# A third pair of weight buffers for the first panel of tile 1 in a diffusion trunk kernel

## The chip, the cores and the metric

The kernel runs on one core of a Trainium2 chip. The metric is the device time of one execution in microseconds. The engines named below are TensorE (PE; its weight loads are PEld), VectorE (DVE), ScalarE (ACT), GpSimd (POOL) and SyncE (SP), which issues the DMAs.

## The reference

Two layers of a trunk over 512 latent tokens (x) and 256 context tokens (ctx), 1024 channels wide, all in float32. What matters here is its beginning, the first half FFN with its modulation:

```python
mx = (silu(c) @ ada_w[i] + ada_b[i]).reshape(B, 1, 9, 1024)     # shift, scale, gate of three places
mc = (silu(c_ctx) @ ada_w[i] + ada_b[i]).reshape(9, 1024)
h = rms_norm(x, norm_g[i, 0]) * (1 + mx[:, :, 1]) + mx[:, :, 0]
u = h @ w_gu                                                    # 1024 -> 2 * 2816
x = x + 0.5 * mx[:, :, 2] * ((silu(u[..., :2816]) * u[..., 2816:]) @ w_down)
```

The context tokens take the same FFN with their own modulation. After it come a mixer (pooling and neighbourhood attention in layer 0, a gated recurrence in layer 1) and a second half FFN; then the same again for layer 1.

## The kernel before

Channels lie on the 128 partitions, the 768 tokens of x and ctx along the free axis. h is kept as eight channel tiles (k = 0 to 7). A matmul in full float32 precision is made of three passes: every operand is split into a high half (a copy to fp32r) and a low half (the operand less its high half), and the passes are w_hi by h_hi, w_hi by h_lo and w_lo by h_hi.

A weight panel is 1024 x 128: one panel of gate or of up columns. Panels are numbered through the whole kernel, 0 and 1 being gate and up of tile 0, 2 and 3 of tile 1. Three engines prepare a panel p, always in the pair of buffers p % 2:

- SyncE loads it into raw (load, line 531), after panel p-2 has been split (semaphore split_ready).
- ScalarE copies it to w_hi (high, line 808; the copy is line 820), after TensorE is done with panel p-2 (panel_used) and the load has landed (raw_landed). It raises hi_done.
- GpSimd subtracts, w_lo = raw - w_hi (low, lines 706 to 711), and raises split_ready, for which TensorE waits.

Each engine has one queue in a written order, and semaphores are the only link between them. The FFN goes over 11 tiles in each half: TensorE makes the gate panel in PSUM pair_a and the up panel in pair_b (tile, line 1793, with panel and k_tile at 1705 and 1696); ScalarE takes silu of pair_a into work_s (silu, line 822, the activation is line 827); VectorE multiplies it with pair_b into work_g (line 1173) and splits the product into the buffer region of g (lines 1176 and 1179). TensorE's next gate panel waits for the silu, its next up panel for the product. Between tiles VectorE also computes a modulation step on the side: sixteen instructions over ada_raw into ada_sums (lines 1129 and 1133), of which TensorE makes use (line 1784); the load of the next ada_raw is issued on SyncE when those sums are done.

The first tile is special. The first modulation is a product on TensorE (line 1932) with a matrix of 64 KB a partition, ada_first, that lies in the region of g, in four chunks; ScalarE copies each result (copy_ada0, line 965). TensorE turns them (line 1940), VectorE adds the bias (mods, line 1370) and forms mod_a (line 1377), and then makes the rows of h one by one with ScalarE: work_s or work_g = resid * mod_a * 1/rms (line 1273), h_hi by ScalarE (line 888), h_lo by VectorE (line 1284), first k = 0 to 3 and then k = 4 to 7, each for the first half of the tokens and then the second. TensorE's opening_panels does tile 0 in the same order, gate and up in turn: 96 matmuls of 384 columns. The panel's last gate matmul raises panel_used to 1, its last up matmul to 2.

After the opening, ScalarE's order is: high of panel 2, silu of tile 0, high of panel 3. A table load of ScalarE (1.28 us) stands before the silu.

Of the kernel before, what the change touches and what calls it, by code (L numbers as in the profile page):

```python
# [26 lines left out]
ALU = mybir.AluOpType  # L27
ACT = mybir.ActivationFunctionType
F32 = mybir.dt.float32
F32R = mybir.dt.float32r  # L30
# [3 lines left out]
P = 128  # L34
D = 1024
KD = D // P
# [7 lines left out]
KC = KF // 2  # L44
# [53 lines left out]
def trunk(nc, x, c, ctx_in, c_ctx, ada_w, ada_b, norm_g, w_gu, w_down, ab_in, ab_out, pool_w,  # L98
# [3 lines left out]
    stages, first, ktiles = [], {}, []  # L102
# [47 lines left out]
    with ExitStack() as stack:  # L150
        top = [16512]

        def at(name, shape, dt, where):
            return nc.alloc_sbuf_tensor_at(name, shape, dt, offset=where)

        def size(shape):
            n = 4
            for s in shape[1:]:
                n *= s
            return (n + 31) // 32 * 32  # L160

        def sb(name, shape, dt=F32):
            where = top[0]
            top[0] += size(shape)
            return at(name, shape, dt, where)

        def psum(name, shape):
            return stack.enter_context(nc.psum_tensor(name, shape, F32))

        def sem(name):  # L170
            return stack.enter_context(nc.semaphore(name))
# [3 lines left out]
        hh = sb("h_hi", [P, KD, T], F32R)  # L175
        hl = sb("h_lo", [P, KD, T], F32R)
# [3 lines left out]
        g_end = top[0]  # L180
        raw = sb("raw", [P, 2, KC * P])
        wh = sb("w_hi", [P, 2, KC * P], F32R)
        wl = sb("w_lo", [P, 2, KC * P], F32R)
# [27 lines left out]
        def alias(start, end):  # L211
            where = [start]

            def take(name, shape, dt=F32):
                a = where[0]
                where[0] += size(shape)
                assert where[0] <= end, (name, where[0], end)
                return at(name, shape, dt, a)

            return take  # L220
# [7 lines left out]
        cvec_pad = later("cvec_padded", [P, KD, QUAD])  # L228
        quads = later("quad_sums", [P, 3, 2])
        ada0 = alias(g_at, g_end)("ada_first", [P, KD, 2 * ADA0 * P])  # L230


        att = alias(g_at, g_end)
# [48 lines left out]
        pA = psum("pair_a", [P, 2 * 512])  # L282
# [5 lines left out]
        def tokens(ps, a, b):  # L288

            return ps[:, LEFT + a:LEFT + b]  # L290

        raw_landed = [sem("raw_landed0"), sem("raw_landed1")]
        hi_done = sem("hi_done")
        split_ready = sem("split_ready")
        panel_used = sem("panel_used")
# [183 lines left out]
        def keys_of(j):  # L479

            return NK + CTX if j < BLOCKS else CTX
# [204 lines left out]
        def _(pool):  # L686
# [26 lines left out]
            def pairs(p0, start, count, kt):  # L713
                with pool.Fori(start, count) as i:
                    for r in range(2):
                        low(i * 2 + (p0 + r), r, kt)

            def ffn(f):
                low(first[f"gu{f}0"], 0, KD)
                low(first[f"gu{f}0"] + 1, 1, KD)  # L720
                pairs(first[f"gu{f}0"], 1, KC, KD)
                pairs(first[f"dn{f}0"], 0, KD // 2, KC)
                pairs(first[f"gu{f}1"], 0, KC, KD)
                pairs(first[f"dn{f}1"], 0, KD // 2, KC)
# [80 lines left out]
        def _(act):  # L805
            chain = chained(act, act_step)

            def high(p, par=None):

                kt = KD  # L810
                if isinstance(p, int):
                    if p >= NPANELS:
                        return
                    par, kt = p % 2, ktiles[p]
                    land = 16 * (p // 2 + 1)
                    if p >= 2:

                        act.wait_ge(panel_used, p - 1)
                    act.wait_ge(raw_landed[par], land)
                nc.scalar.activation(wh[:, par, 0:kt * P], raw[:, par, 0:kt * P], ACT.Copy).then_inc(hi_done, 1)  # L820

            def silu(F, p):

                act.wait_ge(panel_used, p + 1)
                act.wait_ge(gate_up_done, F + 1)
                if f_width[0] == T:
                    nc.scalar.activation(sbuf[:, 0, :], tokens(pA, 0, T), ACT.Silu).then_inc(silu_done, 1)
                else:
                    nc.scalar.activation(sbuf[:, 0, 0:SEQ], pA[:, 0:SEQ], ACT.Silu).then_inc(silu_done, 1)
# [3 lines left out]
            def gate_up(f, h):  # L833
                f_width[0] = SEQ if f == 3 else T
                p0, F0 = first[f"gu{f}{h}"], GU_BEFORE[f, h]
                if p0 == 0:

                    for r in range(2):
                        act.wait_ge(panel_used, r + 1)
                        high(2 + r)  # L840
                        if r == 0:
                            silu(F0, p0)
                with act.Fori(int(p0 == 0), KC - 1) as i:
                    silu(i + F0, i * 2 + p0)
                    for r in range(2):

                        act.wait_ge(panel_used, i * 2 + (p0 + r + 1))
                        act.wait_ge(raw_landed[r], i * 16 + 16 * ((p0 + r) // 2 + 2))
                        high(None, r)
                silu(KC - 1 + F0, 2 * (KC - 1) + p0)  # L850
                high(p0 + 2 * KC)
                high(p0 + 2 * KC + 1)
# [109 lines left out]
            def copy_ada0(n, ps, c0):  # L962

                act.wait_ge(ada0_mm, n + 1)
                nc.scalar.activation(ada0_row[:, n, :], ps[:, c0:c0 + ADA0_W], ACT.Copy).then_inc(ada0_copied, 1)
# [8 lines left out]
            for half in range(2):  # L974
                for k in range(4):
                    high_rows("in", half, k)
                    if half == 1 and k == 1:
                        copy_ada0(3, pC, 512)
                if half == 0:
                    copy_ada0(2, pB, 512)  # L980
            act.wait_ge(coef_done, 2)
            for half in range(2):
                for k in range(4, KD):
# [22 lines left out]
            for s, (t, j) in enumerate(STEPS):  # L1006
                W = keys_of(j)
# [680 lines left out]
        def _(pe):  # L1688
# [7 lines left out]
            def k_tile(ps, par, k, kt, hi, lo, W):  # L1696
                if W == SEQ:
                    return passes(ps[:, 0:SEQ], par, k, hi[:, k, 0:SEQ], lo[:, k, 0:SEQ], k == 0, k == kt - 1)
                w1, w2 = wh[:, par, k * P:(k + 1) * P], wl[:, par, k * P:(k + 1) * P]
                for w, of, begins, ends in ((w1, hi, k == 0, False), (w1, lo, False, False), (w2, hi, False, k == kt - 1)):  # L1700
                    for a in (0, HALF):
                        last = nc.tensor.matmul(tokens(ps, a, a + HALF), w, of[:, k, a:a + HALF], start=begins, stop=ends)  # L1702
                return last

            def panel(ps, par, kt, hi, lo, W, each=None):

                for k in range(kt):
                    if each:
                        each(k)
                    last = k_tile(ps, par, k, kt, hi, lo, W)  # L1710
                last.then_inc(panel_used, 1)
# [76 lines left out]
            def gate_up(f, h, after):  # L1788
                W = SEQ if f == 3 else T
                p0, F0 = first[f"gu{f}{h}"], GU_BEFORE[f, h]  # L1790
                name = f"gu{f}{h}"
                q0 = ada_first.get(name)
                def tile(i, mid=None):

                    pe.wait_ge(split_ready, i * 2 + (p0 + 1))
                    pe.wait_ge(silu_done, i + (F0 + 1))
                    if h == 1:
                        pe.wait_ge(resid_done, UPD[f"dn{f}0"] + KD - 1)
                    panel(pA, 0, KD, hh, hl, W)
                    if mid is not None:  # L1800
                        begin_group(GROUP_OF[name])
                        use_ada(mid, name)

                    pe.wait_ge(split_ready, i * 2 + (p0 + 2))
                    pe.wait_ge(gate_up_done, i + (F0 + 1))
                    if h == 1:
                        pe.wait_ge(resid_done, UPD[f"dn{f}0"] + KD)
                    panel(pB, 1, KD, hh, hl, W)
                    if q0 is not None:
                        use_ada(i + q0, name)  # L1810

                start = 0
                if after is not None:

                    if after == "in":
                        opening_panels(modulation_ends)
                    else:
                        first_panels(p0, after, W, W)
                    start = 1
                    if q0 is not None:  # L1820
                        tile(1, q0)
                        start = 2
                with pe.Fori(start, KC) as i:
                    tile(i)
# [309 lines left out]
            for r in range(2):  # L2134
                k = KR - 1
# [43 lines left out]
```

## Time and profile before

| what | us |
|---|---|
| median of 3 runs (lowest to highest) | 2823.81 (2822.62 to 2825.4) |
| the profiled execution | 2823.51 |
| its span, first to last instruction | 2821.7 |
| TensorE matmuls busy | 2680.0 |
| VectorE busy | 1472.0 |
| GpSimd busy | 886.7 |
| ScalarE busy | 771.8 |
| granted TensorE clock, mean over the span | 0.976 |

The profile names groups of instructions by line, engine, operation and tile; an idle time is put down to the instruction that ended it, after "<-". Times of a timeline count from the span's start. A granted clock of 1.00 is 2.4 GHz, 0.50 is 1.2 GHz. Matmuls overlap in the records: one of 384 columns lasts 0.33 us there, and the next starts about 0.17 us after it.

### The profile page before, as it was taken

The page shows a single profiled execution, that of the slowest core. Times are in us where ns is not written, and L with a number is a line of the kernel's source. Part 1 is how long each engine was busy: PE and PEld are TensorE (multiplying, and loading weights), DVE is VectorE, ACT ScalarE, POOL GpSimd, SP SyncE. Part 2 cuts the span into 40 slices and gives each one's busy share as a digit, 9 for nine tenths or more (in the row PEclk, how much of TensorE's full clock was granted, in tenths as well). Part 3 has the DMA queues.
Part 4 walks back from the last instruction along what each step waited for, and adds up shares of the span by engine and source line. Part 5 has one row for each costly group of instructions (what it writes and reads, how often), then busy time and mean ns, then how long its engine had stood idle before and what let it go on. Part 6 is the DMA issues. An engine that isn't in the chain of part 4 may idle for free.

```text
span 2821.7 us, 40060 instructions
## 1 busy us (share of the span) xinstructions
PE 2680.0 (95%) x15151; PEld 2494.0 (88%) x15151; DVE 1472.0 (52%) x2479; ACT 771.8 (27%) x1044; POOL 886.7 (31%) x367
## 2 busy tenths in 40 slices
PE   6999999999989899999999999999998887899998
PEld 4999999999958899999998999999987775778887
DVE  6666466665373766556656234322258886532233
ACT  4111122222173322111123221111235664332222
POOL 1322232222332232322231333222324443344442
PEclk8999999999999999999999999999999998999999
DMA  6443334423301244334431223222211112233332
GB/s 211 132 126 116 95 121 128 125 73 79 105 24 30 75 136 125 110 101 128 127 113 56 65 61 114 70 62 66 73 37 56 52 52 60 68 97 98 89 105 81
DMA packets 413089, 256.87 MB, mean 91 GB/s; under 512 B 6653, under 2 KB 405846, under 8 KB 413014
## 3 DMA queue, kind: packets, MB, share of 16 engines
q1 hardware_dynamic: 413014, 255.87, 30.3%
q8 instruction: 46, 0.75, 0.1%
q14 instruction: 29, 0.24, 0.0%
HBM read 252.70 MB, written 4.25 MB: 91 GB/s over the span
## 4 chain that ended last, share of the span: by engine, by line
PE 63%; issue 19%; DVE 8%; POOL 5%; ACT 4%; DMA 0%; SPq 0%; POOLq 0%; DVEq 0%; ACTq 0%
PE pair_b L1702 29%; PE pair_a L1702 28%; POOL w_lo L710 5%; DVE ada_sums L1133 1%; DVE decay L1662 1%; DVE decay L1660 1%; PE pair_c L1784 1%; DVE h_lo L1284 1%; DVE gate_i L1656 1%; DVE root L1654 1%; ACT root L1073 1%; ACT decay L1071 1%; PE pair_c L2038 1%; PE pair_r L2056 1%; PE pair_a L1692 1%
## 5 line engine op out<-in xcount | busy, mean ns | idle before, releaser
L710 POOL TENSOR_TENSOR w_lo<-raw,w_hi 128x1024 fp32r<-128x1024 f32 (+3 forms) x302 | 818.5, 2711 | 1733.0 <-ACT w_hi L820 1733.0
L820 ACT ACTIVATE w_hi<-raw 128x1024 fp32r<-128x1024 f32 (+3 forms) x302 | 337.2, 1117 | 1216.5 <-PE pair_b L1702 661.2
L1173 DVE TENSOR_TENSOR work_g<-work_s,pair_b 128x768 f32<-128x768 f32 (+1 forms) x88 | 78.1, 888 | 660.0 <-PE pair_b L1702 499.4
L1133 DVE SCALAR_TENSOR_TENSOR ada_sums<-ada_raw,cvec,ada_sums 128x256 f32<-128x256 f32 x896 | 394.8, 514 | 0.0
L1702 PE MATMUL pair_a<-h_hi,w_hi 128*128 128x384 f32 x1312 | 342.1, 342 | 18.1 <-POOL w_lo L710 17.9
L1702 PE MATMUL pair_a<-h_lo,w_hi 128*128 128x384 f32 x1312 | 335.9, 337 | 0.0
L1702 PE MATMUL pair_a<-h_hi,w_lo 128*128 128x384 f32 x1312 | 335.0, 336 | 0.0
L1702 PE MATMUL pair_b<-h_hi,w_hi 128*128 128x384 f32 x1168 | 296.8, 335 | 0.0
L1702 PE MATMUL pair_b<-h_hi,w_lo 128*128 128x384 f32 x1168 | 296.6, 334 | 0.0
L1702 PE MATMUL pair_b<-h_lo,w_hi 128*128 128x384 f32 x1168 | 296.4, 334 | 0.0
L1702 PEld LDWEIGHTS pair_a<-h_hi,w_hi 128*128 128x128 f32 x1312 | 235.8, 190 | 30.4 <-issue 17.3
L1702 PEld LDWEIGHTS pair_a<-h_lo,w_hi 128*128 128x128 f32 x1312 | 239.4, 190 | 0.0
L1702 PEld LDWEIGHTS pair_a<-h_hi,w_lo 128*128 128x128 f32 x1312 | 238.7, 189 | 0.0
L1702 PEld LDWEIGHTS pair_b<-h_hi,w_hi 128*128 128x128 f32 x1168 | 210.8, 188 | 0.4 <-issue 0.4
L1702 PEld LDWEIGHTS pair_b<-h_lo,w_hi 128*128 128x128 f32 x1168 | 210.9, 188 | 0.0
L1702 PEld LDWEIGHTS pair_b<-h_hi,w_lo 128*128 128x128 f32 x1168 | 210.9, 188 | 0.0
L1202 DVE SCALAR_TENSOR_TENSOR resid<-pair_b,mod_g,resid 128x512 f32<-128x512 f32 (+3 forms) x74 | 42.2, 602 | 310.2 <-PE pair_b L1702 241.0
L1179 DVE TENSOR_TENSOR g_lo<-work_g,g_hi 128x768 f32 (+1 forms) x88 | 165.1, 1876 | 10.8
L1692 PE MATMUL pair_b<-h_hi,w_hi 128*128 128x512 f32 (+3 forms) x352 | 139.3, 396 | 32.1 <-DVE gelu L1641 31.9
L1176 DVE CAST g_hi<-work_g 128x768 f32 (+1 forms) x88 | 155.6, 1768 | 12.6 <-DVE work_g L1173 0.2
L1693 PE MATMUL pair_b<-h_lo,w_hi 128*128 128x512 f32 (+3 forms) x352 | 136.8, 389 | 0.0
L1694 PE MATMUL pair_b<-h_hi,w_lo 128*128 128x512 f32 (+3 forms) x352 | 136.2, 387 | 0.0
(290 smaller groups left out, 4261.4 us busy)
## 6 DMA issues: line engine op xcount, KB each, us to landing
raw<-in_ffn_w_gu_dram SPq DMA_DIRECT2D x176, 512.0 KB, 3.8
ada_raw<-in_ada_w_dram SPq DMA_DIRECT2D x64, 1024.0 KB, 5.1
raw<-in_ffn_w_down_dram SPq DMA_DIRECT2D x64, 704.0 KB, 4.6
raw<-in_rg_w_in_dram SPq DMA_DIRECT2D x20, 512.0 KB, 3.8
ada_first<-in_ada_w_dram SPq DMA_DIRECT2D x4, 2048.0 KB, 13.5
raw<-in_ab_w_in_dram SPq DMA_DIRECT2D x16, 512.0 KB, 4.0
raw<-in_rg_w_out_dram SPq DMA_DIRECT2D x8, 640.0 KB, 4.5
raw<-in_ab_w_out_dram SPq DMA_DIRECT2D x8, 512.0 KB, 4.2
```

The source lines that it names most:

```text
L710: nc.gpsimd.tensor_tensor(wl[:, par, 0:kt * P], raw[:, par, 0:kt * P], wh[:, par, 0:kt * P].bitcast(F32), ALU.subtract).then_inc(split_rea ...
L820: nc.scalar.activation(wh[:, par, 0:kt * P], raw[:, par, 0:kt * P], ACT.Copy).then_inc(hi_done, 1)
L1071: nc.scalar.activation(decay[d][:, :], gate_r[d][:, :], ACT.Exp, bias=rg_scale[:, m:m + 1], scale=rg_scale[:, m:m + 1])
L1133: step = nc.vector.scalar_tensor_tensor(out=sums[v], in0=tiles(k), scalar=c_k, in1=sums[v], op0=ALU.mult, op1=ALU.add)
L1173: nc.vector.tensor_tensor(gbuf[:, 0, 0:W], sbuf[:, 0, 0:W], up, ALU.mult)\
L1176: nc.vector.tensor_copy(gh[:, ds(i, 1), 0:W].rearrange("p o n -> p (o n)"), gbuf[:, 0, 0:W])\
L1179: nc.vector.tensor_tensor(gl[:, ds(i, 1), 0:W].rearrange("p o n -> p (o n)"), gbuf[:, 0, 0:W], gh[:, ds(i, 1), 0:W].rearrange("p o n -> p ...
L1202: return nc.vector.scalar_tensor_tensor(out=resid[:, k, a:b], in0=src, scalar=mod_g[:, SITE[name], k, v:v + 1], in1=resid[:, k, a:b], op0= ...
L1692: nc.tensor.matmul(dst, w1, hi, start=start, stop=False)
L1693: nc.tensor.matmul(dst, w1, lo, start=False, stop=False)
L1694: return nc.tensor.matmul(dst, w2, hi, start=False, stop=stop)
L1702: last = nc.tensor.matmul(tokens(ps, a, a + HALF), w, of[:, k, a:a + HALF], start=begins, stop=ends)
```

## The change

The end of the region of g, 8 KB a partition, gets two more buffers, third_w_hi and third_w_lo. It overlaps the last rows of ada_first and the low halves of the last g tiles. Panel 2, tile 1's gate panel, is split into them instead of into w_hi[0] and w_lo[0]. ScalarE makes its high half after the fourth modulation result and the first four rows of h, ahead of its wait for the second mod_a (coef_done); GpSimd makes the low half behind those of panels 0 and 1. Panel 3 is now split by hand in the same place of GpSimd's order, and its loop starts one tile later. In ScalarE's gate_up the silu of tile 0 comes first, then the high half of panel 3. TensorE's panel for tile 1 reads the new buffers (par None). The raw buffer of panel 2 is still raw[0], and SyncE's order is unchanged.

```diff
+        third = alias(g_end - 2 * size([P, KD * P]), g_end)
+        third_hi = third("third_w_hi", [P, KD * P], F32R)
+        third_lo = third("third_w_lo", [P, KD * P], F32R)
...
 (GpSimd, ffn)
                 low(first[f"gu{f}0"], 0, KD)
                 low(first[f"gu{f}0"] + 1, 1, KD)
-                pairs(first[f"gu{f}0"], 1, KC, KD)
+                if f == 0:
+                    pool.wait_ge(hi_done, 3)
+                    nc.gpsimd.tensor_tensor(third_lo[:, :], raw[:, 0, 0:KD * P], third_hi[:, :].bitcast(F32), ALU.subtract)\
+                        .then_inc(split_ready, 1)
+                    low(3, 1, KD)
+                pairs(first[f"gu{f}0"], 1 + int(f == 0), KC, KD)
...
 (ScalarE, gate_up)
                 if p0 == 0:
 
-                    for r in range(2):
-                        act.wait_ge(panel_used, r + 1)
-                        high(2 + r)
-                        if r == 0:
-                            silu(F0, p0)
+                    silu(F0, p0)
+                    act.wait_ge(panel_used, 2)
+                    high(3)
...
 (ScalarE, ahead of the first FFN)
                 if half == 0:
                     copy_ada0(2, pB, 512)
+            act.wait_ge(raw_landed[0], 32)
+            nc.scalar.activation(third_hi[:, :], raw[:, 0, 0:KD * P], ACT.Copy).then_inc(hi_done, 1)
             act.wait_ge(coef_done, 2)
...
 (TensorE, k_tile)
-                w1, w2 = wh[:, par, k * P:(k + 1) * P], wl[:, par, k * P:(k + 1) * P]
+                if par is None:
+                    w1, w2 = third_hi[:, k * P:(k + 1) * P], third_lo[:, k * P:(k + 1) * P]
+                else:
+                    w1, w2 = wh[:, par, k * P:(k + 1) * P], wl[:, par, k * P:(k + 1) * P]
...
 (TensorE, tile)
-                    panel(pA, 0, KD, hh, hl, W)
+                    panel(pA, None if isinstance(i, int) and p0 == 0 else 0, KD, hh, hl, W)
```

## Rows read from the trace of the kernel before

**Rows 1.** The page's table: busy us (share of the span) x instructions.
```profile
PE 2680.0 (95%) x15151; PEld 2494.0 (88%) x15151; DVE 1472.0 (52%) x2479; ACT 771.8 (27%) x1044; POOL 886.7 (31%) x367
```
**Rows 2.** Waits, 60 to 110 us: in total, times, longest.
```profile
PE pair_a L1702 <- POOL w_lo L710: 5.0, 1, 5.0
```
**Rows 3.** Chain of waits in order of time, 30 to 130 us: start, us, what.
```profile
32.99 2.35 POOL w_lo L710
...
65.94 5.83 POOL w_lo L710
...
71.82 10.63 PE pair_a L1702 x48
...
109.32 8.55 PE pair_a L1702 x48
```
**Rows 4.** Timeline of TensorE: start, us, engine line op, tiles [idle before <-releaser].
```profile
64.03 0.33 PE L1692 MATMUL pair_a<-h_hi,w_hi 128*128 128x384 f32 x1
...
66.46 0.34 PE L1694 MATMUL pair_b<-h_hi,w_lo 128*128 128x384 f32 x1
```
**Rows 5.** Timeline of ScalarE, 54 to 130 us.
```profile
53.41 1.12 ACT L888 ACTIVATE h_hi<-work_s,mods 128x384 fp32r<-128x384 f32 x2 [2.31 <-DVE work_s L1273]
...
64.80 1.06 ACT L820 ACTIVATE w_hi<-raw 128x1024 fp32r<-128x1024 f32 x1 [2.17 <-PE pair_a L1694]
65.88 1.28 ACT L827 ACT_TABLE_LOAD   x1
67.17 0.81 ACT L827 ACTIVATE work_s<-pair_a 128x768 f32<-128x768 f32 x1
```
**Rows 6.** Timeline of VectorE, 52 to 76 us.
```profile
52.16 0.24 DVE L1370 TENSOR_TENSOR mods<-pair_c,cols 128x8 f32<-128x8 f32 x2 [0.28 <-PE pair_c L1940]
...
52.44 0.24 DVE L1377 SCALAR_TENSOR_TENSOR mod_a<-mods,cols 128x4 f32<-128x4 f32 x2
...
62.66 0.75 DVE L1284 SCALAR_TENSOR_TENSOR h_lo<-work_g,mods,h_hi 128x128 fp32r<-128x128 f32 x2 [0.21 <-ACT h_hi L888]
...
63.94 5.63 DVE L1133 SCALAR_TENSOR_TENSOR ada_sums<-ada_raw,cvec,ada_sums 128x256 f32<-128x256 f32 x14
69.48 0.94 DVE L1173 TENSOR_TENSOR work_g<-work_s,pair_b 128x768 f32<-128x768 f32 x1
```
**Rows 7.** Stretches: us, PE, PEld, DVE, ACT, POOL busy (x), PEclk, DMA share, GB/s.
```profile
45.40:49.00 3.60, 3.60 (x18) 0.60 (x17) 2.50 (x8) 0.45 (x2) 0.00 (x0) 0.50 0.00 0
...
71.80:73.00 1.20, 1.18 (x4) 1.18 (x5) 1.08 (x2) 0.00 (x0) 1.20 (x1) 0.50 1.09 387
...
76.00:77.00 1.00, 1.00 (x7) 1.00 (x6) 0.00 (x0) 0.00 (x0) 0.00 (x0) 0.86 0.89 260
...
960.00:961.00 1.00, 0.92 (x3) 0.63 (x3) 1.00 (x5) 0.49 (x2) 0.00 (x0) 0.67 0.00 0
```
**Rows 8.** Timeline of all engines around 1530 us.
```profile
1528.88 3.25 POOL L710 TENSOR_TENSOR w_lo<-raw,w_hi 128x1024 fp32r<-128x1024 f32 x1 [5.20 <-ACT w_hi L820]
...
1530.35 2.20 DVE L1284 SCALAR_TENSOR_TENSOR h_lo<-work_s,mods,h_hi 128x384 fp32r<-128x384 f32 x1
...
1533.00 0.60 DVE L1284 SCALAR_TENSOR_TENSOR h_lo<-work_g,mods,h_hi 128x384 fp32r<-128x384 f32 x1
```
**Rows 9.** Timeline at 84 us; VectorE's group of 84.9 to 87.1 (busy us, mean ns).
```profile
84.40 2.59 POOL L710 TENSOR_TENSOR w_lo<-raw,w_hi 128x1024 fp32r<-128x1024 f32 x1 [9.98 <-ACT w_hi L820]
...
L1133 DVE SCALAR_TENSOR_TENSOR ada_sums<-ada_raw,cvec,ada_sums 128x256 f32<-128x256 f32 x1 | 2.6, 2621 | 0.0
```
**Rows 10.** Timeline of SyncE and VectorE: a load of ada_raw and its first use.
```profile
91.81 0.37 SPq L542 DMA_DIRECT2D ada_raw<-in_ada_w_dram  x1
...
97.07 0.18 DVE L1141 COPY row_hot<-one_hot 128x32 f32 x1 [0.76 <-DMA ada_raw<-in_ada_w_dram]
```
**Rows 11.** Timeline of ScalarE at 981 us: the load before a silu.
```profile
980.89 1.28 ACT L827 ACT_TABLE_LOAD   x1 [11.86 <-PE pair_a L1702]
```
**Rows 12.** Timeline of TensorE at 960 us.
```profile
960.08 0.50 PE L1692 MATMUL pair_a<-h_hi,w_hi 128*128 128x384 f32 x1 [0.52 <-DVE h_lo L1284]
```

## The prediction

> **What bounds the kernel now.** First the page's table of engines: TensorE's matmuls cover 95% of the span [rows 1], so a change saves time only where TensorE stands still or runs slowly. Next the waits from 60 to 110 us: the longest of TensorE is one of 5.0 us of the first matmul into pair_a at line 1702, for w_lo from GpSimd [rows 2]. Then the chain of waits in order of time: the subtraction that writes w_lo from 65.94 us on has 5.83 us on the chain, and tile 1's gate panel starts at 71.82 as it ends [rows 3]. TensorE's timeline gives the other end: 15 matmuls of the opening panels start from 64.03 to 66.46, one every 0.173 us, so the next could start at 66.63 [rows 4]. Last the clock by stretches: it fell from 2.4 to 1.2 GHz while TensorE stood (0.50 at 71.80 to 73.00) and came back between 76 and 77 (0.86) [rows 7]. So the panel's 48 matmuls took 10.63 us, where the same panel two tiles later took 8.55 [rows 3]: 2.08 us are the clock's.
>
> Why is w_lo late? Panel 2 shares w_hi[0] with panel 0. ScalarE can write it only when the opening gate panel is done, at 64.80, for 1.06 us; then a table load (1.28 us) and the silu (0.81) follow [rows 5]. GpSimd starts at 65.94, and its subtraction, 2.35 us where nothing disturbs it, takes 5.83 [rows 3], because VectorE is in its run of 14 ada sums from 63.94, each reading two SBUF operands, which ends at 69.57 [rows 6].
>
> **The change, part by part.**
>
> *The high half moves forward.* ScalarE's copy of panel 2 needs only the weights and the first modulation's matrix to be free. The matrix is free before it, since the copy stands behind copy_ada0(3) on ScalarE, which waits for the last matmul that reads the matrix. The weights: the DMA engines move 0 GB/s at 45.40 to 49.00 [rows 7], so they lie there. ScalarE is idle from 51.10 to 53.41, 53.41 less the idle of 2.31 [rows 5]; copies there start about 0.1 us ahead of the recorded end of the one before, so 51.02 to 52.08. The 1.06 us fit, h_hi of k=4 isn't delayed: cost nothing. Had the weights landed later, the high halves of h would queue behind the wait; the margin is over 2 us beyond 49.
>
> *The low half moves forward, beside VectorE's chain.* GpSimd has nothing to do there and starts 0.08 us after the copy (as 65.94 after 64.80 + 1.06 [rows 3, 5]), at 52.16, until 54.51. Nobody waits for the result itself before 66. But look at VectorE: at 52.16 two additions out of PSUM, at 52.44 the two small mod_a instructions, both operands in SBUF, then the rows of h, the last at 62.66 [rows 6]. All of it is one chain. What happens when a GpSimd subtraction is under way first: at 1528.88 one began, and the h_lo instruction at 1530.35 took 2.20 us instead of 0.60 [rows 8]; at 84.40 another, and one ada sum took 2.62 us, to 87.28, 0.29 after the subtraction's end at 86.99 [rows 9]. So an instruction held up ends as if it had begun about 0.17 us before the subtraction's end. Here the first mod_a would begin in effect at 54.51 - 0.17 = 54.34 instead of 52.44: **1.9 us** later, and with it the chain behind. The bounds of that delay are 0, if mod_a gets in first or GpSimd is the one that waits, as at 65.94, and 2.2 us, the ada sum's.
>
> A sentence of the Trainium skill bears on it (SBUF — State Buffer, "Who interferes with whom"): a VectorE instruction with two SBUF inputs contends with a GpSimd instruction that reads SBUF, and whichever of the two started first makes the other wait to its end. The rows at 1530 and 84 agree, and by that rule the delay here is the 1.9 us, since the subtraction starts 0.28 us ahead of mod_a; without it, it would be 0.
>
> *What TensorE sees of the 1.9 us.* The tightest need is k=7 of the second half: h_lo ends at 62.66 + 0.75 = 63.41, TensorE could start some 0.06 later, and starts at 64.03 [rows 4, 6]. The slack is 0.56, so 1.9 us of delay cost 1.34, and the matmul after a pause takes 0.11 longer in the pipeline: 1.45. (k=6 is ready one row earlier, so the pause comes in two pieces; about 0.9 and 0.4 us is my estimate.)
>
> *Tile 1 starts.* With w_lo there since 54.5, what is late next is the silu, which must empty pair_a. The gate panel's end is seen at 64.80 + 1.45 = 66.25; the table load isn't behind another instruction any more, but I let it start only after that wait: 66.25 + 1.28 + 0.01 + 0.81 = 68.35, TensorE at 68.40. The up panel's matmuls would allow 66.63 + 1.45 = 68.08; that is the bound if the table load runs before the wait. I take 68.40 as the nearest row of a silu after a wait has the load behind it, with 11.86 us of wait ahead of it [rows 11].
>
> *Gain at the start:* 71.82 - 68.40 = 3.42 us. *Gain of clock:* pauses of 0.9, 0.4 and 0.2 us instead of 5.0 leave it at 2.4 GHz, 2.08 us. *Sum: 5.50 us.* Between 0.0 and 2.2 us of chain delay it is from 6.96 (start at 64.80 + 1.28 + 0.01 + 0.81 + 0.04 = 66.94) to 5.2.
>
> *Panel 3.* It needs the end of the opening up panel and the silu: copy at about 68.3 to 69.4, GpSimd from 69.4. The ada sums of VectorE start 1.9 us late too and end at 71.5. If GpSimd is starved until then (as at 65.94) w_lo is there at 73.9, if it goes first at 71.8: TensorE wants it only at 68.40 + 8.55 = 76.95. Cost nothing, cover 3 us. The product work_g (0.94 us, [rows 6]) follows the sums and is done by 75 even in the slower case.
>
> *Transfers on SyncE.* Panel 4's load may be issued earlier (split_ready is 3 at 54.5), but it stands behind the load of ada_raw, which waits for VectorE's sums. That load goes at about 71.7. One issued at 91.81 was used at 97.07 [rows 10]: 5.3 us. So 77.0, needed at about 77.8, after the modulation matmuls that follow the gate panel. It just fits. From there on everything hangs on TensorE as before, and the gain is kept to the end.
>
> *Code:* the number of matmuls, copies, subtractions and bytes is the same. SBUF addresses cost nothing.
>
> **The time.** The profiled execution took 2823.5 us, 1.8 more than its span, and the median is 2823.8. 2823.8 - 5.5 = **2818.3**. 0.2% are 5.6 us, about what a measurement of this kernel can tell from no change: the forecast lies just at that line.
>
> **The rivals.**
>
> *A. Nothing is held up on VectorE.* mod_a gets in ahead, or the operands of these small instructions don't meet GpSimd's. For it: the subtraction and mod_a are only 0.28 us apart, and at 65.94 GpSimd was the loser. Against it: there VectorE's run was on already; here GpSimd comes first. Gain 4.88 + 2.08 = 6.96: 2816.8.
>
> *B. The second modulation load becomes late.* If low of panel 3 goes ahead of VectorE's sums, these end at 73.7 instead of 71.5; the ada_raw load lands at 79.2 rather than 77.0, 1.4 us after VectorE wants it, and the 6.2 us of sums are late at the end of the up panel by about as much. For it: the ada sum held up at 84.40. Against: 65.94 was the reverse. Gain 5.5 - 1.4 = 4.1: 2819.7. Together with a longer pause it ends at 2820.8.
>
> *C. The clock falls in the opening: the other side.* The short pauses of k=6 and k=7 come at the place where TensorE was otherwise steady. For it: at 960 to 961 the clock fell to 0.67 though the pause just ahead was 0.52 us [rows 7, 12]. Against: the pauses here are two, and all 15 matmuls up to 66.46 follow each other closely [rows 4]. At 1.2 GHz a matmul takes 0.32 (the 0.64 of a pair) and not 0.173. 15 matmuls of the opening and all 48 of tile 1 would cost 63 x 0.147 = 9.3 us instead of the 2.08 that the kernel before paid: 3.42 + 2.08 - 9.3 = -3.8, so 2827.6, slower than before. It decides from 5.50 / 0.147 = 37 slow matmuls on.
>
> *D. It doesn't do what it says:* the copy waits for something later and panel 2 starts as before, 2823.8. Only a late landing could do it, and the DMA engines were idle.
>
> **How the numbers follow.** The forecast 55%, A 25%, B (with longer pauses) 14%, C 4%, D 2%. The forecast's own spread is 2817.8 to 2818.9 (table load ahead of the wait or not, delay 1.7 to 2.2). The range from 2815.9, below A by the spread of medians, to 2820.8 takes in A, the forecast and B; it leaves out C and D and a few per cent of edges. Faster by over 0.2% is nearly all of A and under half of the forecast: 0.5. Within 0.2% the rest of the forecast, B, D and most of C: 0.47. Slower by over 0.2%, that is beyond 2829.4, only an extreme of C: 0.03.
>
> **What would show it.** The subtraction into third_lo near 52.2 for about 2.4 us, right or wrong beside a mod_a of about 2 us at 52.44; h_lo's last near 64.6 to 65.3; pauses in the opening matmuls before k=6 and k=7 with h_lo as their releaser; the panel into pair_a at line 1702 starting near 68.4, released by ScalarE's silu, in 8.55 us at a clock of 1.00. Wrong would be: a mod_a of 0.2 us (A), a wait of row_hot for the ada_raw DMA before tile 2 (B), a clock under 1.00 between 60 and 77 (C), or a start still released by GpSimd.

## The result, and the profile after

The changed kernel takes 2817.43 us (median of 16 runs, 2815.51 to 2819.49), the kernel before beside it 2823.73 us (16 runs). The ratio is 0.9976, 95% interval 0.9969 to 0.9983: 6.3 us faster, between 4.8 and 8.8. The prediction had 2818.3, 5.5 us faster. The profiled execution has a span of 2815.9 us; TensorE is busy for 2675.8 us, 4.2 less than in [rows 1].

The timeline of ScalarE in the changed kernel, against [rows 5] (start, us, engine, line, operation, tiles, and in brackets the idle time before it):

```profile
51.79 1.04 ACT L988 ACTIVATE third_w_hi<-raw 128x1024 fp32r<-128x1024 f32 x1
...
65.38 1.28 ACT L835 ACT_TABLE_LOAD   x1
67.03 0.81 ACT L835 ACTIVATE work_s<-pair_a 128x768 f32<-128x768 f32 x1 [0.36 <-PE pair_a L1702]
...
79.44 1.06 ACT L828 ACTIVATE w_hi<-raw 128x1024 fp32r<-128x1024 f32 x1 [1.11 <-DMA raw<-in_ffn_w_gu_dram]
```

The table load stands ahead of the wait for the gate panel: it ends at 66.66, and the wait of 0.36 us comes after it. The last row is panel 4's copy, which now waits for its load.

GpSimd and VectorE in the same kernel, against [rows 6]:

```profile
52.91 2.40 POOL L726 TENSOR_TENSOR third_w_lo<-raw,third_w_hi 128x1024 fp32r<-128x1024 f32 x1 [17.74 <-ACT third_w_hi L988]
70.29 4.27 POOL L713 TENSOR_TENSOR w_lo<-raw,w_hi 128x1024 fp32r<-128x1024 f32 x1 [14.98 <-ACT w_hi L828]
...
52.94 0.24 DVE L1378 TENSOR_TENSOR mods<-pair_c,cols 128x8 f32<-128x8 f32 x2 [0.27 <-PE pair_c L1951]
53.21 2.19 DVE L1385 SCALAR_TENSOR_TENSOR mod_a<-mods,cols 128x4 f32<-128x4 f32 x2
```

The subtraction runs from 52.91 to 55.31. The two mod_a instructions, 0.24 us in [rows 6], take 2.19 us and end just behind it. That is the price: 1.95 us of delay for VectorE's chain.

TensorE in the same kernel, against [rows 4]:

```profile
65.24 0.45 PE L1700 MATMUL pair_a<-h_hi,w_hi 128*128 128x384 f32 x1 [0.52 <-DVE h_lo L1292]
...
66.20 0.44 PE L1700 MATMUL pair_a<-h_hi,w_hi 128*128 128x384 f32 x1 [0.17 <-DVE h_lo L1292]
...
68.91 0.51 PE L1713 MATMUL pair_a<-h_hi,third_w_hi 128*128 128x384 f32 x2
```

The opening matmuls pause ahead of k=6 (0.52 us idle) and k=7 (0.17), for h_lo. Tile 1 follows the opening without a gap, at 68.91 instead of 71.82. The 5.0 us of [rows 2] are gone.

Two stretches of the changed kernel, against [rows 7] (PE, PEld, DVE, ACT, POOL busy, PEclk, DMA share, GB/s), show the clock at its upper level, 2.4 GHz, in the pauses and after them:

```profile
64.00:66.20 2.20, 1.52 (x7) 0.88 (x7) 1.99 (x8) 1.68 (x4) 0.00 (x0) 1.00 0.00 0
66.20:77.00 10.80, 10.80 (x62) 10.80 (x63) 9.58 (x20) 2.34 (x3) 4.27 (x1) 1.00 0.32 103
```

And the chain of waits in order of time, against [rows 3]:

```profile
69.07 8.32 PE pair_a L1713 x48
...
104.09 8.55 PE pair_a L1713 x48
```

The first row is tile 1's gate panel, 8.32 us instead of 10.63, though not quite comparable: where TensorE comes straight from other matmuls the chain counts 0.16 us of overlap to the one before. The second is tile 3's gate panel.

**How runs are compared below.** The start of the profile is not the same in every execution, so I measure from VectorE's mods instruction at the end of the first modulation (52.16 in [rows 6]): T1 to the start of tile 1's gate panel, T2 from there to tile 3's gate panel, after which all these kernels repeat the same tile every 17.2 us. Before: T1 = 71.82 - 52.16 = 19.66, T2 = 109.32 - 71.82 = 37.50, together 57.16. After: 15.97 and 35.18, together 51.15. So 3.69 us come from the earlier start, 2.32 from what follows, and the sum, 6.0, is the measured 6.3 within its interval. From tile 3's gate panel to the end of the span it is 2712.4 us before and 2711.8 after, and 2710.5 to 2714.5 in all the profiles below: what the change gains, it gains ahead of tile 3.

### The profile page after: what moved, and what is told of

Read it like the earlier page. It is cut to its first block, busy times and chain, and to the rows that moved or that the text cites. A ratio compares the mean times of both kernels' runs of the same rounds, so it can differ in the third digit from the quotient of the medians.

```text
span 2815.9 us, 40055 instructions
## 1 busy us (share of the span) xinstructions
PE 2675.8 (95%) x15151; PEld 2491.9 (88%) x15151; DVE 1472.2 (52%) x2479; ACT 771.5 (27%) x1044; POOL 884.1 (31%) x367
## 4 chain that ended last, share of the span: by engine, by line
PE 64%; issue 19%; DVE 8%; POOL 5%; ACT 4%; DMA 0%; SPq 0%; POOLq 0%; DVEq 0%; ACTq 0%
PE pair_b L1713 29%; PE pair_a L1713 28%; POOL w_lo L713 5%; DVE ada_sums L1141 1%; DVE h_lo L1292 1%; DVE decay L1670 1%; DVE decay L1668 1%; PE pair_c L1795 1%; PE pair_c L2049 1%; DVE gate_i L1664 1%; DVE root L1662 1%; ACT root L1081 1%; ACT decay L1079 1%; PE pair_a L1700 1%; PE pair_r L2067 1%
## 5 line engine op out<-in xcount | busy, mean ns | idle before, releaser
L1713 PE MATMUL pair_a<-h_hi,w_hi 128*128 128x384 f32 x1296 | 335.9, 340 | 12.2 <-POOL w_lo L713 12.1
```

## Experiments

My theory after the result: the early split gains what was forecast; its price is that GpSimd's subtraction holds up VectorE's mod_a; and the clock's 2.1 us are a gain of their own. The rivals: the mod_a row was chance or the pauses have another cause; the slow panel came from what ran beside it; part of the gain was the silu's new place.

| kernel | T1 | T2 | T1 + T2 less before | median us | before beside it | ratio, 95% interval |
|---|---|---|---|---|---|---|
| changed (first) | 15.97 | 35.18 | -6.0 | 2817.43 | 2823.73 | 0.9976 (0.9969 to 0.9983) |
| changed (again) | 15.46 | 35.18 | -6.5 | 2817.39 | 2824.56 | 0.9974 (0.9965 to 0.9983) |
| e1_early | 14.47 | 35.22 | -7.5 | 2816.20 | 2824.56 | 0.9971 (0.9961 to 0.9982) |
| e1_again | 14.47 | 35.36 | -7.3 | 2817.10 | 2823.54 | 0.9973 (0.9962 to 0.9983) |
| e2_late_low | 14.47 | 40.92 | -1.8 | 2821.11 | 2824.56 | 0.9988 (0.9979 to 0.9997) |
| e3_order | 19.67 | 37.77 | +0.3 | 2824.25 | 2823.54 | 1.0003 (0.9994 to 1.0012) |
| e4_warm | 19.71 | 35.49 | -2.0 | 2821.49 | 2824.56 | 0.9991 (0.9982 to 1.0000) |
| e5_pieces | 14.71 | 35.18 | -7.3 | 2816.88 | 2823.54 | 0.9973 (0.9963 to 0.9983) |
| e6_table | 16.43 | 35.46 | -5.3 | 2819.09 (one run) | 2823.54 | none |
| e7_loads | 14.47 | 36.62 | -6.1 | 2816.49 | 2824.00 | 0.9975 (0.9965 to 0.9986) |

**The changed kernel again.**

> The changed kernel once more, for the others of this call. 2817 to 2818 us. Theory: VectorE's first mod_a is held up by about 1.95 us by the subtraction into third_lo, and the opening matmuls pause before k=6 and k=7 of the second half. Rival: the mod_a of 2.19 us in the one profile was chance; then it takes 0.24 us here and there is no pause.

```profile
50.23 2.39 POOL L726 TENSOR_TENSOR third_w_lo<-raw,third_w_hi 128x1024 fp32r<-128x1024 f32 x1 [15.42 <-ACT third_w_hi L988]
...
50.76 0.24 DVE L1378 TENSOR_TENSOR mods<-pair_c,cols 128x8 f32<-128x8 f32 x2 [0.77 <-PE pair_c L1951]
51.03 1.68 DVE L1385 SCALAR_TENSOR_TENSOR mod_a<-mods,cols 128x4 f32<-128x4 f32 x2
```

In this timeline of GpSimd and VectorE mod_a comes 0.80 us after the subtraction, not 0.30, and takes 1.68 us, not 2.19: it ends at 52.71, 0.09 after the subtraction, as it ended 0.09 after it above. The delay isn't chance, and its size follows from how much of the subtraction is left. T1 is shorter by the same 0.51. Mods, with one operand in PSUM, is not held up: it began 0.53 us into the subtraction and took its 0.24 us.

**e1: the third pair split 5 us earlier.** third_hi moves to free memory behind ada_sums, third_lo to the last 4 KB of g, and ScalarE's copy stands ahead of copy_ada0(3):

```diff
+        third_hi = at("third_w_hi", [P, KD * P], F32R, top[0])
+        third_lo = at("third_w_lo", [P, KD * P], F32R, g_end - size([P, KD * P]))
...
                     if half == 1 and k == 1:
+                        act.wait_ge(raw_landed[0], 32)
+                        nc.scalar.activation(third_hi[:, :], raw[:, 0, 0:KD * P], ACT.Copy).then_inc(hi_done, 1)
                         copy_ada0(3, pC, 512)
```

> Third pair split 5 us earlier: ScalarE copies it in its idle time ahead of copy_ada0(3), so GpSimd subtracts while VectorE waits; third_hi lies in free memory behind ada_sums, third_lo keeps its place in g. Theory (the subtraction holds VectorE's two-operand instructions up, which costs 1.4 us of pauses in the opening): mod_a takes 0.24 us, no pause before k=6 and k=7, tile 1 starts 17.65 us after the first opening matmul instead of 19.07, time 1.4 us below the changed kernel. Rival (the pauses have another cause, such as the copy on ScalarE): pauses remain, same time as the changed kernel.

```profile
46.54 2.61 POOL L725 TENSOR_TENSOR third_w_lo<-raw,third_w_hi 128x1024 fp32r<-128x1024 f32 x1 [11.54 <-ACT third_w_hi L984]
...
51.19 0.24 DVE L1384 SCALAR_TENSOR_TENSOR mod_a<-mods,cols 128x4 f32<-128x4 f32 x2
...
65.38 0.51 PE L1712 MATMUL pair_a<-h_hi,third_w_hi 128*128 128x384 f32 x2
```

The same two rows in its timeline, and the start of tile 1: the subtraction ends at 49.15, mod_a takes 0.24 us again, TensorE's opening has no pause, and T1 is 14.47, 1.50 below the changed kernel. The pauses went with the early copy and subtraction together; e2 leaves the copy where it was and moves the subtraction alone. The expected lead of 1.4 us in the time is not established: 1.2 us below the changed kernel of the same call, with intervals that overlap widely.

> The kernel with the third pair split 5 us earlier once more, for a better interval. Theory: 7 to 8.5 us below the kernel before. Rival (its lead over the changed kernel was chance): 6 to 6.5 us below.

The second set gives 6.4 us below before, which the rival had, while its trace repeats T1 = 14.47 to the digit. The scatter of the whole-kernel time (2813.0 to 2820.1 here) is larger than 1.5 us; the last section says where it comes from. That e1 beats the changed kernel rests on the traces, not on the times.

**e2: the subtraction late.** In the changed kernel `pool.wait_ge(h_ready, 2 * KD)` ahead of it, nothing else.

> Third pair's high half as in the changed kernel, but GpSimd's subtraction waits until all sixteen rows of h are ready, when VectorE begins its ada sums. Theory (who starts first keeps the other out, and a run of two-operand instructions starves GpSimd to its end): VectorE's sums start about 0.1 us earlier than the subtraction, which takes 5.8 to 8.5 us; tile 1 starts at 71.5 to 72 with a cold clock, 2822 to 2824 us, nearly all of the gain lost. Rival (GpSimd gets the port at the first gap): subtraction 2.4 to 2.9 us, ready at 66, no pause in the opening, time 1.4 us below the changed kernel.

Both were wrong in part. Timeline of GpSimd, VectorE, SyncE, ScalarE and TensorE, rows picked:

```profile
64.30 2.45 POOL L727 TENSOR_TENSOR third_w_lo<-raw,third_w_hi 128x1024 fp32r<-128x1024 f32 x1 [29.36 <-DVE h_lo L1293]
68.74 2.41 POOL L713 TENSOR_TENSOR w_lo<-raw,w_hi 128x1024 fp32r<-128x1024 f32 x1 [1.99 <-ACT w_hi L829]
...
64.15 2.75 DVE L1138 TENSOR_SCALAR ada_sums<-ada_raw,cvec 128x256 f32<-128x256 f32 x2
66.82 7.78 DVE L1142 SCALAR_TENSOR_TENSOR ada_sums<-ada_raw,cvec,ada_sums 128x256 f32<-128x256 f32 x14
...
74.77 0.37 SPq L545 DMA_DIRECT2D ada_raw<-in_ada_w_dram  x1
75.71 1.27 SPq L538 DMA_DIRECT2D raw<-in_ffn_w_gu_dram  x2
...
82.82 1.06 ACT L829 ACTIVATE w_hi<-raw 128x1024 fp32r<-128x1024 f32 x1 [6.05 <-DMA raw<-in_ffn_w_gu_dram]
...
86.18 0.43 PE L1796 MATMUL pair_c<-ada_sums,row_hot 128*32 128x128 f32 x8 [1.24 <-DVE ada_sums L1142]
88.48 1.00 PE L1714 MATMUL pair_a<-h_hi,w_hi 128*128 128x384 f32 x2 [1.87 <-POOL w_lo L713]
```

GpSimd wasn't starved: both subtractions took 2.4 us and VectorE's sums the delay (2.75 us for two instructions that take 0.61, 7.78 for fourteen that take 5.63). Mod_a took 0.24 us with ScalarE's copy in its old place, and tile 1 started without a pause (T1 14.47, as in e1): the pauses come from the subtraction, not from the copy. But the sums ended at 74.60, so SyncE issued the ada_raw load only at 74.77; panel 4's load, written behind it, went at 75.71 or later and was waited for until 82.82; tile 2's gate panel waited for its w_lo and, with a clock that had fallen, took 11.12 us. T2 grew to 40.92. This is rival B of the prediction, with a longer arm than it had there: it named the late sums, and not the weights queued behind their load.

**e7: the same, with the loads in another order.** SyncE issues the loads of panels 4 and 5 ahead of the second ada_raw:

```diff
+                        gate_up(1, lambda: None)
+                        gate_up(2, lambda: None)
+                        load_ada(ADA0 + 1, ADA0 + 1, 0)
+                        load_ada(ADA0 + 2, ADA0 + 2, 0)
-                    with_ada(ada_first.get(f"gu{f}{h}"), int(p0 == 0), KC, gate_up)
+                    with_ada(ada_first.get(f"gu{f}{h}"), 3 * int(p0 == 0), KC, gate_up)
```

> The kernel in which GpSimd's subtraction waits for all rows of h (e2_late_low), with one more change: SyncE issues the loads of panels 4 and 5 ahead of the second load of ada_raw, not behind it. Theory (that kernel lost 5.7 us between tile 1 and tile 3 because panel 4's load stood behind the ada_raw load, which waits for VectorE's late sums): ScalarE's copy of panel 4 no longer waits for a DMA, tile 2 starts without a wait for w_lo and in 8.5 us instead of 11.1, 4 to 5 us below that kernel, 2816 to 2818. Rival (TensorE waits for the late ada sums themselves, the load is only coincident): the wait of 1.2 us for the sums and the cold panel after it stay, under 1 us gained.

```profile
PE pair_c L1800 <- DVE ada_sums L1146: 1.4, 1, 1.4
ACT w_hi L833 <- PE pair_b L1707: 1.3, 1, 1.3
...
85.05 8.52 PE pair_a L1718 x48
```

Its waits from 60 to 105 us have none of ScalarE for a DMA and none of TensorE for w_lo; tile 2's gate panel takes 8.52 us (last line, from the chain). T1 + T2 is 4.3 us below e2: the theory. The rival's part is there too, as 1.4 us of waiting for the sums; VectorE in turn waits 4.0 us, in two waits, for ada_raw loads, the first of which now goes behind those of panels 4 and 5.

**e3: the silu first, alone.** In the kernel before, `silu(F0, p0)` ahead of both high halves.

> The kernel before with one part of the change alone: the silu of tile 0 ahead of panel 2's high half on ScalarE, no third pair. Theory (the gain needs panel 2 to be split early; the silu's place alone brings nothing): panel 2's copy starts 0.8 us later, since the silu goes first (its table load ahead of the wait), GpSimd's subtraction is starved by the ada sums to about 69.5 all the same and ends at 71.8, tile 1 starts where it did, within 0.3 us, and the time is that of the kernel before. Rival (the order of the silu is part of the gain): faster by 1 us or more.

```profile
64.09 1.05 ACT L820 ACTIVATE w_hi<-raw 128x1024 fp32r<-128x1024 f32 x1
...
65.22 7.83 POOL L710 TENSOR_TENSOR w_lo<-raw,w_hi 128x1024 fp32r<-128x1024 f32 x2 [30.35 <-ACT w_hi L820]
...
62.57 5.63 DVE L1132 SCALAR_TENSOR_TENSOR ada_sums<-ada_raw,cvec,ada_sums 128x256 f32<-128x256 f32 x14
...
70.46 1.01 PE L1701 MATMUL pair_a<-h_hi,w_hi 128*128 128x384 f32 x2 [5.04 <-POOL w_lo L710]
```

T1 is 19.67, as before. The copy came 0.7 us later, and it made no difference, for GpSimd got its turn only when the sums ended (68.20). The place of the silu is no part of the gain.

**e4: only the clock.** Ahead of tile 1 of the kernel before, 26 matmuls whose results nobody reads:

```diff
                         opening_panels(modulation_ends)
+                        for _ in range(26):
+                            nc.tensor.matmul(pR[:, 0:HALF], hh[:, 0, 0:P], hh[:, 0, 0:HALF], start=True, stop=True)
```

> The kernel before with 26 more matmuls of 384 columns (4.5 us) into pair_r between the opening and tile 1's first panel, whose results nobody reads. They fill the wait for w_lo and change nothing else. Theory (of the change's gain 2.1 us are the clock's): tile 1's first panel starts near 71.8 as before but takes 8.5 us instead of 10.6, clock 1.00 throughout, time 2.1 us below before. Rival (the slow panel comes from VectorE, GpSimd or the transfers that run beside it): 10.6 us and no gain.

```profile
67.19 4.67 PE L1818 MATMUL pair_r<-h_hi 128*128 128x384 f32 x26
...
72.43 0.62 PE L1702 MATMUL pair_a<-h_hi,w_hi 128*128 128x384 f32 x2 [0.57 <-POOL w_lo L710]
...
72.43 8.61 PE pair_a L1702 x48
```

TensorE's timeline, and the panel in the chain: the matmuls fill the wait, tile 1 starts at the same distance (T1 19.71), and its gate panel takes 8.61 us instead of 10.63, at a granted clock of 1.00 from 60 to 77 us. T2 is 2.0 us shorter, with VectorE, GpSimd and the transfers running beside it as before. The time, 3.1 us below with an interval from 0 to 5.1, agrees and says little.

**e5: the subtraction in four pieces** of 256 columns:

```diff
+                    for q in range(4):
+                        part = slice(q * 2 * P, (q + 1) * 2 * P)
+                        last = nc.gpsimd.tensor_tensor(third_lo[:, part], raw[:, 0, part], third_hi[:, part].bitcast(F32),
+                                                       ALU.subtract)
+                    last.then_inc(split_ready, 1)
```

> The changed kernel with the subtraction into third_lo in four instructions of 256 columns. Theory (GpSimd holds the port for one instruction at a time): mod_a is held up to the end of the first or second piece only, 0.3 to 1.0 us instead of 1.4 to 1.9, the pauses before k=6 and k=7 shrink to under 0.4 us together, 0.7 to 1.4 us below the changed kernel. Rival (it is held as long as GpSimd has work queued): mod_a takes 1.7 to 2.4 us as before.

```profile
52.85 2.83 POOL L728 TENSOR_TENSOR third_w_lo<-raw,third_w_hi 128x256 fp32r<-128x256 f32 x4 [18.01 <-ACT third_w_hi L991]
...
53.17 0.51 DVE L1388 SCALAR_TENSOR_TENSOR mod_a<-mods,cols 128x4 f32<-128x4 f32 x2
...
55.08 1.02 DVE L1295 SCALAR_TENSOR_TENSOR h_lo<-work_s,mods,h_hi 128x384 fp32r<-128x384 f32 x1 [0.22 <-ACT h_hi L897]
```

mod_a comes 0.32 us after the start of the subtraction, nearly as above, and takes 0.51 us instead of 2.19, just below the 0.3 to 1.0 us expected. A later piece holds up an h_lo as well (1.02 us instead of 0.61): 0.27 and 0.41 us of delay in all. T1 is 14.71, 0.24 above e1's. So VectorE waits for one instruction of GpSimd and not for all it has queued. For 0.4 us more of GpSimd's time the pieces bring nearly all that e1 brings.

**e6: the table load kept behind the wait**, by a tiny Sqrt on ScalarE between the wait for the gate panel and the silu.

> The changed kernel with a tiny Sqrt on ScalarE between the wait for the opening gate panel and the silu, so that the silu's table load can't run ahead of that wait. Theory (in the changed kernel the load was hidden before the wait, where the prediction had it after): silu ends 0.2 + 1.3 us later, which is after TensorE's last up matmul, and tile 1 starts 0.3 to 0.5 us later, counted from the last opening matmul. Rival (the silu isn't what tile 1 waits for at all): it starts without a gap.

```profile
64.92 0.20 ACT L847 ACTIVATE std<-ones 128x1 f32<-128x1 f32 x1 [1.67 <-PE pair_a L1704]
65.14 1.28 ACT L835 ACT_TABLE_LOAD   x1
66.44 0.81 ACT L835 ACTIVATE work_s<-pair_a 128x768 f32<-128x768 f32 x1
...
67.39 0.58 PE L1715 MATMUL pair_a<-h_hi,third_w_hi 128*128 128x384 f32 x2 [0.42 <-ACT work_s L835]
```

Timelines of ScalarE and TensorE: the silu ends at 67.25, tile 1 starts at 67.39 after 0.42 us idle. The last up matmul started at 66.63, so the next could have gone at 66.80: 0.59 us late, somewhat more than expected. Of that 0.22 us is the Sqrt itself (64.92 to 65.14), so a load that waits costs 0.37. The silu is what tile 1 would wait for next; in the changed kernel the early table load hides it.

## Why the prediction was right, and where it was off

- **The bound.** Right: a wait for w_lo, and a cold panel behind it, at the one place.
- **The copy into third_hi.** Forecast to fit ScalarE's idle time with nothing delayed. It runs at 51.79, and the next h_hi waits for VectorE (3.31 us), not for it.
- **The subtraction and mod_a.** Forecast 1.9 us of delay, measured 1.95 and 1.44 in two profiles; e1, e2 and e5 show that it is the subtraction that does it. The Trainium skill's rule (SBUF — State Buffer, "Who interferes with whom"), that whichever of the two starts first holds the other up to its end, agrees with these rows. Rival A is out.
- **The pauses.** Forecast 1.45 us, measured 1.50 (T1 of the changed kernel less e1's). By the starts of the matmuls they are three: k=5, 6 and 7 came 0.17, 0.68 and 0.33 us late, and the matmul behind each 0.11 us more. The prediction had two, of 0.9 and 0.4. Its reckoning, the delay less a slack of 0.56 plus 0.11, also gives the other two kernels: 0.99 for the 1.44 us of the second profile (T1 0.99 above e1's), and 0.23 for the 0.68 us of e5 (0.24).
- **The silu: the step that failed.** The prediction took the table load to run after the wait and tile 1 to start at T1 = 68.40 - 52.16 = 16.24. The load ran before the wait, as it did in e2 and e3 too, and T1 was 15.97; the prediction's bound for that case, 68.08, is 15.92. The price of a load behind the wait, 0.32 us in the prediction, is 0.37 by e6. (The T1 of e6 is only 0.46 above the changed kernel's, as its mod_a took 2.06 us and not 2.19.) The row taken as the nearest [rows 11] is a silu inside a loop, and this one stands outside; whether that makes the difference was not tried.
- **The clock.** Forecast 2.08 us; e4 alone gives 2.0.
- **After tile 1.** Forecast as unchanged. It brought 0.24 us more: T2 is 2.32 us shorter, of which the clock is 2.08. The ada sum held up in [rows 9] isn't held up in the changed kernel, where the fourteen take 5.63 us and GpSimd waits instead:

```profile
78.82 5.63 DVE L1141 SCALAR_TENSOR_TENSOR ada_sums<-ada_raw,cvec,ada_sums 128x256 f32<-128x256 f32 x14
80.58 6.11 POOL L713 TENSOR_TENSOR w_lo<-raw,w_hi 128x1024 fp32r<-128x1024 f32 x1 [6.01 <-ACT w_hi L828]
```

  This part is in a measure luck. Where the fourteen took 7.76 or 7.77 us (e1_again, e4, e6), T2 is 35.36 to 35.49, where they were not held up (changed, e1_early, e5) 35.18 to 35.22, and e1's two profiles are of one program.
- **Transfers.** The prediction had the ada_raw load issued near 71.7 and in time. It went at 72.48, which is 71.70 on the time of the kernel before (mods came 0.78 us later here), and VectorE waited for TensorE, not for it. Panel 3's w_lo was there at 74.56, 73.78 on that time, where the slower of the two cases forecast had 73.9. That panel 4's weights come late (1.11 us of ScalarE's time, with cover) was missed; e2 shows that this and not the ada_raw load alone is the near danger.
- **The sum.** 5.50 forecast, 6.0 in the traces, 6.3 in the times. The change came out 0.24% faster, above the 0.2% at which the forecast lay; the table load and the 0.24 us of T2 make up the difference in the traces. The median is 0.4 us below the forecast's own spread of 2817.8 to 2818.9, and the times by themselves (4.8 to 8.8 us) don't tell the forecast from rival A, whose gain was 6.96: that A is out rests on the rows of mod_a. The clock did not fall in the opening (rival C), and the change does what it says (rival D).

## What to carry to other kernels

A wait removed from the matrix engine is worth its length and, if the clock falls in it, the slow matmuls behind it; read both and add them. Work moved to an idle engine isn't free: GpSimd's subtraction made 0.24 us of VectorE's tight chain into 2.19. Look which instructions of such a chain it can hold up (here those with two SBUF operands, and some with one, as the last section shows; not mods, with an operand in PSUM), and move the work to where the chain pauses (e1), or cut it into short instructions (e5). Before any reordering, walk the DMA queue: a load whose own condition is met early can still stand behind one that waits for something late.

## What the runs showed of the hardware that was not expected

**The start of the kernel varies, and the clock with it.** The first modulation's end, mods on VectorE, came at 50.76 to 54.80 us in the profiles, in e1's two at 50.91 and 54.80. Stretches of e1_again:

```profile
40.00:42.00 2.00, 2.00 (x14) 0.67 (x18) 1.58 (x6) 0.39 (x1) 0.00 (x0) 0.50 1.13 272
42.00:44.00 2.00, 1.88 (x12) 0.15 (x4) 1.78 (x5) 1.29 (x3) 0.00 (x0) 0.50 0.69 201
```

and of e1_early, the same program:

```profile
40.00:42.00 2.00, 0.00 (x0) 0.00 (x0) 2.00 (x5) 0.93 (x2) 0.00 (x0) 1.00 1.15 276
42.00:44.00 2.00, 0.68 (x7) 0.71 (x7) 1.85 (x6) 1.10 (x2) 0.00 (x0) 1.00 0.65 189
```

In the first TensorE is at 1.2 GHz and still at work on the modulation, where in the second it is at 2.4 GHz and done: the same sixteen matmuls take 3.64 us and 1.92. What sets the clock in one execution and not in the other, the traces don't show. The spans of the two differ by 7.3 us, of which 3.9 are there before tile 1. Differences of 1 or 2 us between kernels are below what some ten runs tell, and were read from distances inside a trace.

**Who wins in a run of two-operand instructions isn't settled.** In the kernel before, at 65.94, GpSimd's subtraction began during VectorE's ada sums and got its turn only at their end; so it was in e3, and in the changed kernel at 70.29 and 80.58. In e2 it got in after at most one of them, twice, as in [rows 9]. What decides between the two was not tried.

**VectorE instructions with one SBUF tensor operand were held up too.** Two rows of the changed kernel, a CAST that begins during the subtraction of 70.29 to 74.56, and the same one tile later ahead of the next:

```profile
73.32 1.66 DVE L1184 CAST g_hi<-work_g 128x768 f32 x1 [0.15 <-DVE work_g L1181]
...
87.63 0.56 DVE L1184 CAST g_hi<-work_g 128x768 f32 x1
```

In e2 the CAST at 75.62, with no subtraction under way, took 0.56 us as well. The two TENSOR_SCALAR of e2, which read ada_raw and a column of scalars, took 2.75 us instead of 0.61. So counting the SBUF operands does not find every instruction that can be held up.
